# Taking the filler products off TensorE in a fused transformer block with a routed mixture of experts

### What is the reference?

```python
ada = c_act @ w_ada[l] + b_ada[l]
sh1, sc1, g1, sh2, sc2, g2 = jnp.split(ada, N_ADA, axis=-1)
h = modulate(rms_norm(x, norm1_g[l]), sh1, sc1)
proj = h @ w_in[l]
...
x = x + g1[:, None, :] * (y @ w_out[l])
h2 = modulate(rms_norm(x, norm2_g[l]), sh2, sc2)
x = x + g2[:, None, :] * moe(h2, ...)
return rms_norm(x, final_g)

# in moe:
combine = grouped_router(hf, router_w, router_b)
for e in range(N_EXPERTS):
    act = jax.nn.silu(hf @ w_gate[e]) * (hf @ w_up[e])
    out = out + combine[:, e:e + 1] * (act @ w_down[e])
```

### What was edited?

The helper that issues the filler and its four calls are taken out. Nothing else differs: the waits and all other instructions stay in their order.

```diff
-            def keep_clock_up(b, n):
-                for _ in range(n):
-                    mm(bank[:, b, :], ident[:], xs[:, 0, 0:BANK], start=True, stop=True)
...
             pe.wait_ge(s_hT, 1)
-            keep_clock_up(0, 3)
             chunk(0, 0, True)
...
             m.then_inc(s_lg, 1)
-            keep_clock_up(6, 10)
             pe.wait_ge(s_mask, 1)
...
-            keep_clock_up(6, 5)
             turn_rows(0, 16)
             in_proj(-1, 0, range(0, 4), 0, 2)
...
             turn_act(1, E)
-            keep_clock_up(1, 3)
             pe.wait_ge(s_fTlo, E)
```

### What does the profiler show before the change?

The page is one execution under the profiler, slowest core; times in us unless marked ns, Lnnn a source line. Parts: engine busy times, 40 slices in busy tenths (PEclk is TensorE's granted clock), DMA queues, the critical chain, the costliest instruction groups (busy, mean ns, idle before and its releaser), DMA issues.

```text
span 577.3 us, 7088 instructions
## 1 busy us (share of the span) xinstructions
PE 535.2 (93%) x2530; PEld 408.9 (71%) x2531; DVE 405.0 (70%) x450; ACT 302.7 (52%) x376; POOL 124.5 (22%) x89
## 2 busy tenths in 40 slices
PE   1789999999998999878899999999999999999984
PEld 0268888885846788236788888888888888888741
DVE  1142205262669407787899999999999999999737
ACT  3156413140061105604778777788778787787503
POOL 0029523370045302630021110111101111000050
PEclk9999999999998999997999999999999999999999
DMA  8999624227979731315999999999999999997084
GB/s 332 413 387 401 270 74 144 77 73 291 406 268 392 255 141 74 147 50 189 339 350 386 396 400 404 401 394 398 401 402 399 394 401 401 403 397 293 37 298 176
DMA packets 64122, 171.11 MB, mean 296 GB/s; under 512 B 4362, under 2 KB 5458, under 8 KB 61028
## 3 DMA queue, kind: packets, MB, share of 16 engines
q1 hardware_dynamic: 56512, 151.04, 68.6%
q0 software_dynamic: 4032, 14.68, 6.6%
q10 hardware_dynamic: 3556, 5.09, 2.5%
HBM read 158.73 MB, written 12.08 MB: 296 GB/s over the span
## 4 chain that ended last, share of the span: by engine, by line
PE 80%; DVE 11%; DMA 5%; ACT 1%; issue 1%; SPq 1%; POOL 0%; DVEq 0%; POOLq 0%
PE bank L1294 23%; PE bank L1296 23%; PE bank L1295 23%; DMA ring<-in_w_ada 4%; PE bank L1242 3%; PE bank L1433 2%; PE bank L1289 2%; DVE ring_lo L1016 2%; DVE h_tok L909 2%; DMA y_back<-y_dram,row_of 1%; PE bank L1459 1%; DVE hT_lo L883 1%; PE bank L1257 1%; DVE hT_hi L882 1%; PE bank L1340 1%
## 5 line engine op out<-in xcount | busy, mean ns | idle before, releaser
L576 ACT ACTIVATE w_hi<-ring 128x1024 fp32r<-128x1024 f32 x220 | 218.5, 1059 | 33.1 <-PE bank L1296 13.9
L1016 DVE TENSOR_TENSOR ring_lo<-ring,w_hi 128x2048 fp32r<-128x2048 f32 x96 | 215.5, 2287 | 12.6 <-ACT w_hi L576 12.6
L1294 PE MATMUL bank<-w_hi,xT_hi 128*128 128x512 f32 x256 | 102.6, 401 | 3.5 <-DVE xT_lo L1025 3.0
L1296 PE MATMUL bank<-ring_lo,xT_hi 128*128 128x512 f32 x256 | 100.8, 394 | 0.0
L1295 PE MATMUL bank<-w_hi,xT_lo 128*128 128x512 f32 x256 | 100.7, 393 | 0.0
L468 POOL TENSOR_TENSOR ring_lo<-ring,w_hi 128x1024 fp32r<-128x1024 f32 x28 | 68.9, 2486 | 107.3 <-ACT w_hi L576 107.3
L1294 PEld LDWEIGHTS bank<-w_hi,xT_hi 128*128 128x128 f32 x256 | 48.7, 190 | 14.0 <-DVE xT_lo L1025 3.5
L1296 PEld LDWEIGHTS bank<-ring_lo,xT_hi 128*128 128x128 f32 x256 | 48.6, 190 | 10.6
L1295 PEld LDWEIGHTS bank<-w_hi,xT_lo 128*128 128x128 f32 x256 | 48.7, 190 | 9.7
L473 POOL COPY tok_now<-tok_of 128x1 int32 (+1 forms) x16 | 12.8, 804 | 195.7 <-PE bank L1433 180.9
L1294 PE MATMUL bank<-w_hi,hT_hi 128*128 128x512 f32 x128 | 50.8, 397 | 2.0 <-DVE ada L870 1.9
(11 more groups left out here) (218 smaller groups left out, 659.5 us busy)
## 6 DMA issues: line engine op xcount, KB each, us to landing
ring<-in_exp_w_gate SPq DMA_DIRECT2D x32, 1024.0 KB, 11.1
ring<-in_exp_w_up SPq DMA_DIRECT2D x32, 1024.0 KB, 12.0
ring<-in_exp_w_down SPq DMA_DIRECT2D x32, 1024.0 KB, 11.9
ring<-in_w_ada SPq DMA_DIRECT2D x24, 1024.0 KB, 13.6
ring<-in_w_in SPq DMA_DIRECT2D x10, 1024.0 KB, 15.2
y_dram<-y_rows SPq DMA_DIRECT2D x15, 512.0 KB, 12.9
ring<-in_w_out SPq DMA_DIRECT2D x4, 1024.0 KB, 14.2
xs<-in_x ACTq DMA_DIRECT2D x4, 512.0 KB, 7.2
```

What stands on the lines that cost most here:

```text
L576: nc.scalar.activation(w_hi[:, p % SLOTS, :], raw_of(p), ACT.Copy).then_inc(hi_ready, 1)
L1016: v.tensor_tensor(ring_lo[u][:], ring[:, u, :], w_hi[:, p % SLOTS:p % SLOTS + 2, :].bitcast(F32) .rearrange("p a n -> p (a n)"), ALU.subtr ...
L1294: mm(out_ap, a_hi, b_hi, start=first, stop=False)
L1296: return mm(out_ap, a_hi, b_lo, start=False, stop=last)
```

### What were the times without the change?

| what | value |
|---|---|
| time, median of 3 runs | 578.67 us (578.27 to 579.81) |
| the profiled execution, its span | 579.1 us, 577.3 us |
| TensorE busy | 535.2 us (93%) |
| VectorE, ScalarE busy | 405.0 us (70%), 302.7 us (52%) |
| filler at the first split (3 calls) | starts 39.09 us, 2.74 us |
| filler ahead of the mask (10 calls) | starts 240.49 us, 8.83 us |
| filler ahead of the first gather (5 calls) | starts 252.15 us, 4.54 us |
| filler ahead of the last split (3 calls) | starts 544.67 us, 2.74 us |
| start to start of the expert products, 262.65 to 267.35 us | 0.43 us |
| start to start of the same products after 267.64 us | 0.23 us |
| experts 300 to 320 us | TensorE 20.00 us busy, VectorE 20.00 us busy |

### Did it help?

Run time went up by 1.1%.

With no filler the kernel takes 585.79 us (median of 4 runs, 579.94 to 587.75), the kernel before 578.82 us beside it. The ratio is 1.0108, with a 95% interval of 1.0070 to 1.0147: slower by about 1.1%. One of the four, at 579.94 us, shows next to no loss.

A forecast was written before the change was run, and what follows sets the result against it. TensorE was taken to bound the kernel through the projections and experts. The terms -1.0 + 0.6 - 0.5 = -0.9 us gave 577.9 us, no measurable change, with a range of 576.6 to 581.2 us.

The forecast's parts named there:

- The forecast's own sum of -0.9 us: Whole kernel: -1.0 us at the mask, +0.6 us for the lower clock, -0.5 us at the last split.
- 0.6 us lost there to the clock: Router: without filler the clock falls earlier, so rank products take about 0.5 us more and one-hot products 0.1 us.
- The gain at the mask: Router: mask ready at 248.07 us, rank products start at 249.16 us behind the filler; up to 1.0 us comes back.
- The gain of 0.5 us at the last split: Split ends at 546.24 us, next product starts at 546.85 us; about 0.5 us comes back.
- nothing would move at the gather: First gather: VectorE's split, queued behind 8.9 us of other work, sets the start at 262.49 us; removal gives nothing.
- The tail risk at the first split: TensorE idles about 2.6 us; a clock fall would slow some 12 first-chunk products, up to 2.4 us; three chances in ten.
- The named way to a slower kernel: Clock falls at the first site (+2.4 us) and the experts' slow start doubles (+2.4 us), ending at 582.6 us.

### Why was the prediction wrong?

The kernel became 1.1% slower where no measurable change was forecast (577.9 us, range 576.6 to 581.2 us), and not for a reason that the forecast had named. (The forecast's own sum of -0.9 us, taken from 578.67 us, gives 577.8 us; the tenth changes nothing.)

**The main cause is where TensorE's code stands, not the filler.** The filler was 21 calls of four TensorE instructions each (two loads of weights and two products), 84 in all. Without them the code behind is fetched later in the run: one fetch moved from 535.9 us, 9.5 us ahead of the last store of an expert output, to 547.8 us, 1.1 us behind that store's issue. The store then landed 4.6 us after its issue instead of 2.6 us. This is shown from both sides. With no filler, but with 84 instructions of tiny products at the start of the kernel, in a wait for the first data, the time went from 583.25 us (ratio to the kernel before 1.0083, 1.0055 to 1.0110) back to 579.02 us (1.0012, 0.9988 to 1.0036). With every filler in place and 184 such instructions at the start (the fetches come about every 256 instructions, so this moves them as 72 fewer would) it rose to 585.65 us (1.0124, 1.0088 to 1.0160), and its store landed after 4.3 us. In eleven traces the stretch from that store's issue to the end takes 31.7 to 32.1 us where no fetch meets it and 36.9 to 37.5 us in the three where one does.

**How 2 us of a store become 5.** In the traces before and after, the gather of the outputs starts 2.0 us later relative to the store's issue (5.52 against 3.50 us). Its first rows take another 1.2 us (8.45 against 7.27 us from its start to the products). It now runs closer to a 0.5 MB load of the final gain, which is issued 1.2 instead of 4.0 us behind it, but that this load slows it is not shown: the load comes 0.6 to 2.3 us behind the gather's start in the three traces with the loss and 3.2 to 4.1 us in the other eight, yet among the three the first rows take longest, 10.2 us, where the load comes latest. Meanwhile TensorE, which waited for nothing there before, idles 3.9 us, the granted clock goes to 0.5 (1.2 GHz), the four product instructions with the first gathered rows take 3.78 instead of 1.88 us, and the second start of such products comes 1.8 us later relative to the first (6.14 against 4.34 us). 2.0 + 1.2 + 1.8 = 5.0 us, the 36.9 less 31.9 us of the stretch. In the kernel with every filler and 184 instructions ahead the same three terms are 1.7 + 3.0 + 0.9 us. That the late landing starts all this is read from the traces; no run delayed the store by other means.

**The step that failed** is the one that was never written as a term: that removal acts at the four sites and nowhere else. The sum had only sites (1.0 us back at the mask, 0.6 us lost there to the clock, 0.5 us back at the last split), so all it could put on the slow side was a low clock at two of them. What it put at nothing, the place of the code behind the sites, measured 5.0 us in the stretch from the last store of an expert output to the end.

**The gain at the mask was right in place and too small in size.** It counted 1.0 us back and 0.5 + 0.1 us lost to small products at the low clock. The loss did not come: from the end of the mask to VectorE's first read of the ranks it was 1.62 us and is 0.63 us, so 1.0 us was gained whole, and from there to the token list it is 2.65 us in both. With this filler alone out the kernel took 577.22 us, 1.5 us faster (0.9944 to 0.9981): 1.0 us from the start of the rank products, and in its trace the experts also start at the high clock (1.00 over 262 to 266 us against 0.50 before), behind a filler that stretches to 7.53 us.

**The gain of 0.5 us at the last split was right in the trace**, where 0.61 us became 0.05 us. With that filler alone out the kernel took 578.40 us, 0.3 us faster, which is within the noise (0.9971 to 1.0002).

**That nothing would move at the gather was right.** From the token list to the first expert product it takes 10.15 us with and without filler, VectorE's split ending it, and the expert products start at the low clock in both, twelve at a step of 0.43 us. With that filler alone out the ratio was 1.0000.

**The tail risk at the first split was of the right kind.** With that filler alone out the clock fell at 41.6 us in its trace (mean 0.63 over 42 to 46 us) and the median was 0.9 us higher, inside an interval that holds no change (0.9984 to 1.0032). In the traces with no filler it fell there in one (the kernel with 84 instructions of tiny products put ahead) and not in two. So the fall happens in some executions; its cost stayed within the noise, and it is not the main loss.

**The named way to a slower kernel did not happen.** It was a fall at the first split together with a slow start of the experts twice as long, 582.6 us. The clock was indeed low for 24 us through the router (245 to 269 us), but with the two router fillers out, and low as long, the kernel took 577.87 us (ratio 0.9997, 0.9978 to 1.0017). That leaves room for a cost of a us or two that uses up the gain at the mask, and none for 5 us.

**Part of the single trace is not the change.** 2.67 us of its 6.3 us came from a clock that fell at 187 us in a wait without filler. The same wait is there before; in that trace the clock had fallen at 175 us instead, and the later wait was 1.5 instead of 3.1 us long. Which of the two happens differs from trace to trace. The Trainium skill says in "TensorE: Matmul & The Clock Gate", section "What's actually happening", that the clock's monitor runs freely and does not start anew with a kernel; the traces are in keeping with it, the fall coming at 174 to 176 us in some, at 187 or 189 us in two, and at neither in others.

The Trainium skill, page "Runtime: NRT & Kernel Launch", section "Instruction fetch mechanics", says that instructions come in blocks of 16 KiB, 256 of them. This case agrees: a fetch is one packet of 0.02 MB, and in the trace before 1769 TensorE records lie in the seven steps between fetches from 55.9 to 240.8 us, 253 to a step. The page also calls the price of crossing a block mostly hidden. It was hidden for TensorE here too, whose products keep their step of 0.23 us through the fetch at 547.8 us, but not for the store beside it, where the measurement decides: 5 us.

What stays open is how one 16 KiB packet holds one DMA engine's eight data packets of the store back by some 2 us. The two fetch packets in the 6 us around the store take 2.5% of 16 engines, 1.2 us each, which is over half of it; the rest was not measured. Nor do the fetches of the tail keep the step of 256 instructions: they lie 16.3 us apart in the trace before (535.9 and 552.2 us) and 3.6 us apart in the one after (547.8 and 551.4 us). Open too is why one of the ten executions without filler took 579.94 us where the other nine took 582.2 to 587.8 us.

### What carries over to other kernels?

Taking instructions out moves the later instruction fetches of that engine, and one that lands on a transfer somebody waits for can cost more than the instructions did (5 us here); when a removal makes a kernel slower, put the same number of idle instructions back where they cost nothing and see whether the time returns. Price filler by the wait it fills: where it outlasts the wait it costs (1.0 us at the mask), where another engine ends the wait it may be worth nothing (ratio 1.0000 with the filler ahead of the gather gone). And compare the time from a fixed late event to the end across all traces at hand: 31.9 against 37 us here separated the cause from the clock's chance falls within each run.

### What did the runs show of the hardware that was not expected?

- A fetch of TensorE's instructions shares the DMA engines with data. Beside a store of 0.5 MB (144 packets) it made the landing 4.3 to 5.2 instead of 2.6 us in three of three traces where it came 1.1 to 2.2 us behind the issue, and in none of eight where the fetches came 4.6 us or more ahead of the issue or 4.5 us or more behind it.
- 184 more instructions ahead of all others moved the first fetch from 33.0 to 16.3 us, so the fetches follow TensorE's place in its code.
- The small fp16 rank products took nearly the same time at the low clock as at the high one: from the first to VectorE's read 0.53 us before (249.16 to 249.69 us) and 0.58 us after (250.37 to 250.95 us).
- Filler that starts at the low clock lasts longer, 7.53 instead of 4.54 us for five calls, and in that one trace, with the filler ahead of the mask gone, the clock rose while it ran: it was high again from 256.6 us, ahead of the experts.
